# A recurrence computed in place in PSUM, and a feed-forward that ends tile by tile

## What was changed

In `states`, the turned inputs, the scans' results and one of the products of the turning back stay in PSUM (`bu`); only the other product (`cross`) lies in SBUF, and the buffer `turned` is gone. The second feed-forward takes its last two chunks out of the loop: after chunk 14 both ups of chunk 15 come first, then the down of the first half of chunk 14 and that of chunk 15 accumulate in banks 4 to 7 with one addition for both, and the second half of both accumulates in banks 0 to 3. There, each output tile signals as it is done, and is added, squared (ScalarE) and scaled by its column (ScalarE) by itself; TensorE's sum over the partitions takes two tiles of squares, the total of tiles 0 to 6 and tile 7. At the end VectorE multiplies pairs of tiles by the row; for two pairs GpSimd adds to x, for the other two the product goes to PSUM and VectorE adds it.

```diff
@@ def multiply_unit
+                if tile_done is not None and o < len(outs) - 1:
+                    ins.then_inc(tile_done, 1)
...
@@ def states
                             step.done(tt(cross, bu, sin2, ALU.mult))
                             step.done(tt(bu, bu, cos2, ALU.mult))
-                            step.done(tt(turned[:, 0, :, :], bu[:, 0, :, :], cross[:, 1, :, :], ALU.add))
-                            step.done(tt(turned[:, 1, :, :], bu[:, 1, :, :], cross[:, 0, :, :], ALU.subtract))
+                            step.done(tt(bu[:, 0, :, :], bu[:, 0, :, :], cross[:, 1, :, :], ALU.add))
+                            step.done(tt(bu[:, 1, :, :], bu[:, 1, :, :], cross[:, 0, :, :], ALU.subtract))
                             for j in range(4):
                                 mag = MAG4[:, l, 4 * ct + j:4 * ct + j + 1].to_broadcast([P, NC])
                                 for r in range(2):
-                                    step.done(dve.tensor_tensor_scan(cross[:, r, j, :], mag, turned[:, r, j, :], 0.0,
+                                    step.done(dve.tensor_tensor_scan(bu[:, r, j, :], mag, bu[:, r, j, :], 0.0,
                                                                      ALU.mult, ALU.add))
-                            step.done(tt(bu, cross, cos2, ALU.mult))
-                            step.done(tt(turned, cross, sin2, ALU.mult))
+                            step.done(tt(cross, bu, sin2, ALU.mult))
+                            step.done(tt(bu, bu, cos2, ALU.mult))
                             last = slice(0, NC - 1)
-                            step.done(tt(xo[:, 0, :, 1:NC], bu[:, 0, :, last], turned[:, 1, :, last], ALU.subtract))
-                            sx.done(tt(xo[:, 1, :, 1:NC], bu[:, 1, :, last], turned[:, 0, :, last], ALU.add))
+                            step.done(tt(xo[:, 0, :, 1:NC], bu[:, 0, :, last], cross[:, 1, :, last], ALU.subtract))
+                            sx.done(tt(xo[:, 1, :, 1:NC], bu[:, 1, :, last], cross[:, 0, :, last], ALU.add))
...
@@ ffn2, SyncE: order of the loads and stores
+                        load_chunk(last - 1, last_u - per, 0)
                         for n in range(2):
-                            load_down(chunks - 1, total - 2 + n, 0, n)
+                            load_up(last, last_u + n, 0, n)
+                        for n in range(4):
+                            load_down(last - 1 + n % 2, last_u + ups + n, 0, n // 2)
...
                         for kt in range(0, KD, 2):
-                            sp.wait_ge(x_done, 3 * (kt // 2) + 2)
-                            sp.wait_ge(x_done_odd, kt // 2 + 1)
+                            if kt % 4 == 0:
+                                sp.wait_ge(x_done_odd, kt // 4 + 1)
+                            else:
+                                sp.wait_ge(x_done, kt // 4 + 1)
                             sp.dma_start(out[:, kt:kt + 2, :], x[:, kt:kt + 2, :]).then_inc(out_done, 16)
...
@@ ffn2, GpSimd
-                        for kt in range(1, KD, 2):
-                            pool.wait_ge(x_done, 3 * (kt // 2) + 3)
-                            pool.tensor_tensor(x[:, kt, :], x[:, kt, :], sums[:, kt, :], ALU.add).then_inc(x_done_odd, 1)
+                        for kt in range(0, KD, 4):
+                            pool.wait_ge(pair_scaled, kt // 4 + 1)
+                            pool.tensor_tensor(x[:, kt:kt + 2, :], x[:, kt:kt + 2, :], sums[:, kt:kt + 2, :], ALU.add)\
+                                .then_inc(x_done_odd, 1)
...
@@ ffn2, TensorE
-                        go_down(chunks - 1, total - 2, 0, 0, (chunks - 1) % 2, False)
-                        go_down(chunks - 1, total - 1, 0, 1, (chunks - 1) % 2, False)
-                        pe_sum(pe, sq, SUM_BANK, square_sum, 2)
+                        chunk(last - 1, last_u - per, 0, (last - 1) % 2)
+                        for n in range(ups):
+                            go_up(last, last_u + n, 0, n, last % 2, False)
+                        pe.wait_ge(hid_lo_done, last)
+                        pe.wait_ge(down_free, 2 * (last - 1))
+                        down(last_u + ups, 0, (last - 1) % 2, stop=False)
+                        pe.wait_ge(hid_lo_done, last + 1)
+                        down(last_u + ups + 1, 0, last % 2, start=False)
+                        pe.wait_ge(th_done, last + 1)
+                        down(last_u + ups + 2, 0, (last - 1) % 2, bank=0, stop=False)
+                        down(last_u + ups + 3, 0, last % 2, bank=0, start=False, tile_done=down_tile)
+                        pe.wait_ge(square_sum, 2)
+                        pe.wait_ge(squares, 2 * KD)
+                        pe_sum(pe, sq[:, 0:KD:KD - 1, :], SUM_BANK, n_sq=2)
                         pe_spread(pe, rstd, SPREAD_BANK, rstd_done, 1)
...
@@ ffn2, ScalarE
                         for kt in range(KD):
-                            if kt % 4 == 0:
-                                act.wait_ge(down_free, 2 * chunks - 1 + kt // 4)
+                            if kt < 4:
+                                act.wait_ge(down_free, 2 * last - 1)
+                            else:
+                                act.wait_ge(tile_added, kt - 3)
                             act.activation(sq[:, kt, :], sums[:, kt, :], ACT.Square).then_inc(squares, 1)
+                            act.activation(sums[:, kt, :], sums[:, kt, :], ACT.Identity, scale=scale[:, 8 + kt:9 + kt], bias=0.0)\
+                                .then_inc(out_scaled, 1)
...
@@ ffn2, VectorE
-                        for n in range(2):
-                            add_down(total - 2 + n, 0, n)
-                        dve_add_squares(dve, step, sq, KD, 1)
+                        chunk(last - 1, last_u - per, 0, (last - 1) % 2, True)
+                        chunk(last, last_u, 0, last % 2, False)
+                        add_down(last_u + ups + 1, 0, 0)
+
+                        def add_square(kt):
+                            dve.wait_ge(squares, KD + kt + 1)
+                            (Count(dve, square_sum, 1) if kt == KD - 2 else step).done(
+                                tt(sq[:, 0, :], sq[:, 0, :], sq[:, kt, :], ALU.add))
+
+                        for kt in range(1, 4):
+                            add_square(kt)
+                        added = Count(dve, tile_added)
+                        for kt in range(4, KD):
+                            if kt < KD - 1:
+                                dve.wait_ge(down_tile, kt - 3)
+                            else:
+                                multiplied(dve, total - 1)
+                            added.done(tt(sums[:, kt, :], sums[:, kt, :], ps[:, kt - 4, :], ALU.add))
+                            if kt > 4:
+                                add_square(kt - 1)
                         dve_mean(dve, SUM_BANK, 1, cm)
                         dve.wait_ge(spread, 2)
-                        xd = Count(dve, x_done)
-                        for kt in range(KD):
-                            xd.done(stt(sums[:, kt, :], sums[:, kt, :], scale[:, 8 + kt:9 + kt],
-                                        ps[:, SPREAD_BANK, :], ALU.mult, ALU.mult))
-                            if kt % 2 == 0:
-                                xd.done(tt(x[:, kt, :], x[:, kt, :], sums[:, kt, :], ALU.add))
+                        dve.wait_ge(out_scaled, KD)
+                        ready, xd = Count(dve, pair_scaled), Count(dve, x_done)
+                        row = ps[:, SPREAD_BANK, :].unsqueeze(1).to_broadcast([P, 2, T])
+                        for kt in range(0, KD, 4):
+                            ready.done(tt(sums[:, kt:kt + 2, :], sums[:, kt:kt + 2, :], row, ALU.mult))
+                            there = ps[:, 2 * (kt // 4):2 * (kt // 4) + 2, :]
+                            step.done(tt(there, sums[:, kt + 2:kt + 4, :], row, ALU.mult))
+                            xd.done(tt(x[:, kt + 2:kt + 4, :], x[:, kt + 2:kt + 4, :], there, ALU.add))
```

More of the change, by code:

```diff
@@ L218, in rest_unit, with multiply_unit @@
                 .then_inc(lo_done[s], 1)
-        def multiply_unit(pe, u, outs, rhs, first, last, turn0=0, only=None, ready=None, between=None):
+        def multiply_unit(pe, u, outs, rhs, first, last, turn0=0, only=None, ready=None, between=None,
+                          tile_done=None):
             s, turn = place(u, turn0)
@@ L462, in build @@
         x_done_odd = sem("x_done_odd")
+        down_tile = sem("down_tile")
+        tile_added = sem("tile_added")
+        out_scaled = sem("out_scaled")
+        pair_scaled = sem("pair_scaled")
         spilled = sem("spilled")
@@ L548, in mixer1 @@
                 cross = scr[:, 0:2 * T].rearrange("p (r j c) -> p r j c", r=2, j=4)
-                turned = scr[:, 2 * T:4 * T].rearrange("p (r j c) -> p r j c", r=2, j=4)
                 v1, v2 = ga[:, 2, :], ga[:, 3, :]
@@ L1674, in ffn2 @@
             peeled = 2
-            n_rounds = (chunks - peeled) // 2
+            n_rounds = (chunks - peeled - 2) // 2
```

(33 more changed lines are left out.)

## The program it belongs to

```python
def s5_ssm(u, a_re, a_im, b_re, b_im, c_re, c_im, d, log_dt):
    ...
    lam_bar = jnp.exp(lam * dt)
    bu = jnp.einsum("blgh,gph->blgp", uf.astype(jnp.complex64), b_bar)
    ...
    _, states = lax.associative_scan(combine, (a_elems, bu), axis=1)
    y = jnp.einsum("blgp,ghp->blgh", states, c_c).real
    y = y + d.astype(jnp.float32).reshape(SSM_GROUPS, SSM_GROUP) * uf
```

```python
        h = rms_norm(x, pre_norm2[l]) * (1.0 + sc2) + sh2
        f = jnp.square(jax.nn.relu(h @ w_ff1[l])) @ w_ff2[l]
        x = x + g2 * rms_norm(f, post_norm2[l])
    return x
```

## Baseline

| | |
|---|---|
| time, median of 3 (lowest to highest) | 2807.41 us (2806.69 to 2809.19) |
| the profiled execution's own time | 2811.51 us, span 2809.4 us |
| busy share of the span | TensorE 94%, VectorE 54%, GpSimd 40%, ScalarE 33% |
| mean granted clock of TensorE | 0.96 |
| all 64 scans of the recurrences (line 1193), VectorE | 52.1 us busy |
| last squares (line 1828), ScalarE, 128x512 | 2.19 us for four |
| one addition of two 128x512 tiles in x (line 1890), alone | 0.69 us |
| first of the last eight multiplications (line 1887) | starts at 2793.76 us of the span |
| an output transfer of 512 KB | 2.8 us from issue to landing (median of 4) |

### Its profile

The page is one execution under the profiler, slowest core; times in us unless marked ns, Lnnn a source line. Parts: engine busy times, 40 slices in busy tenths (PEclk is TensorE's granted clock), DMA queues, the critical chain, the costliest instruction groups (busy, mean ns, idle before and its releaser), DMA issues. The chain is left out here.

```text
span 2809.4 us, 32426 instructions
## 1 busy us (share of the span) xinstructions
PE 2639.8 (94%) x12732; PEld 2093.6 (75%) x12732; DVE 1503.7 (54%) x1800; ACT 921.3 (33%) x1306; POOL 1126.3 (40%) x507
## 2 busy tenths in 40 slices
PE   6999999999999999999999999599999998799995
PEld 5777778788888777778788888487776676588884
DVE  7995435743344896535663333498645654533334
ACT  4332443322223332343322222343234533322221
POOL 3333334344443424334354443178822233344442
PEclk9999999999999999999999999799999989799997
DMA  5222223343334212222333432222211102232221
GB/s 157 67 61 80 75 75 98 100 155 120 119 105 145 76 53 76 79 74 84 113 120 129 133 127 90 88 90 76 90 53 49 50 30 90 75 97 91 90 90 38
DMA packets 226618, 253.39 MB, mean 90 GB/s; under 512 B 9024, under 2 KB 202944, under 8 KB 226240
## 3 DMA queue, kind: packets, MB, share of 16 engines
q1 hardware_dynamic: 226176, 251.18, 28.5%
q10 hardware_dynamic: 320, 0.52, 0.1%
HBM read 246.96 MB, written 4.19 MB: 89 GB/s over the span
## 5 line engine op out<-in xcount | busy, mean ns | idle before, releaser
L217 POOL TENSOR_TENSOR sb_w_lo<-sb_raw,sb_w_hi 128x1024 fp32r<-128x1024 f32 x404 | 989.1, 2459 | 1424.4 <-ACT sb_w_hi L212 1422.4
L238 PE MATMUL ps<-sb_a_hi,sb_w_hi 128*128 128x512 f32 x1472 | 607.0, 412 | 36.0 <-POOL sb_w_lo L217 18.2
L212 ACT ACTIVATE sb_w_hi<-sb_raw 128x1024 fp32r<-128x1024 f32 x404 | 422.9, 1056 | 620.2 <-PE ps L240 540.9
L239 PE MATMUL ps<-sb_a_lo,sb_w_hi 128*128 128x512 f32 x1472 | 589.8, 401 | 0.0
L240 PE MATMUL ps<-sb_a_hi,sb_w_lo 128*128 128x512 f32 x1472 | 588.7, 400 | 0.0
L238 PE MATMUL ps<-sb_b_hi,sb_w_hi 128*128 128x512 f32 x960 | 382.9, 399 | 8.1 <-PEq L189 4.3
L238 PEld LDWEIGHTS ps<-sb_a_hi,sb_w_hi 128*128 128x128 f32 x1472 | 281.8, 191 | 135.0 <-issue 31.1
L240 PE MATMUL ps<-sb_b_hi,sb_w_lo 128*128 128x512 f32 x960 | 381.4, 397 | 0.0
L239 PE MATMUL ps<-sb_b_lo,sb_w_hi 128*128 128x512 f32 x960 | 381.3, 397 | 0.0
L240 PEld LDWEIGHTS ps<-sb_a_hi,sb_w_lo 128*128 128x128 f32 x1472 | 281.2, 191 | 69.3
L239 PEld LDWEIGHTS ps<-sb_a_lo,sb_w_hi 128*128 128x128 f32 x1472 | 281.9, 191 | 65.2 <-issue 2.4
(11 more groups left out here) (338 smaller groups left out, 2921.0 us busy)
## 6 DMA issues: line engine op xcount, KB each, us to landing
sb_raw<-in_w_in_dram SPq DMA_DIRECT2D x148, 512.0 KB, 3.7
sb_raw<-in_w_ffn_in_dram SPq DMA_DIRECT2D x88, 512.0 KB, 5.2
sb_raw<-in_w_ff_dram SPq DMA_DIRECT2D x64, 512.0 KB, 3.7
sb_ada<-in_w_ada_dram SPq DMA_DIRECT2D x48, 512.0 KB, 4.2
sb_raw<-in_w_ffn_out_dram SPq DMA_DIRECT2D x44, 512.0 KB, 3.6
sb_raw<-in_w_mix_o_dram SPq DMA_DIRECT2D x16, 512.0 KB, 3.4
sb_raw<-in_w_conv_o_dram SPq DMA_DIRECT2D x8, 512.0 KB, 3.5
sb_raw<-in_w_attn_o_dram SPq DMA_DIRECT2D x8, 512.0 KB, 3.5
```

What stands on the lines that cost most here:

```text
L212: act.activation(w_hi[:, s, :], raw[:, s, :], ACT.Copy).then_inc(hi_done[s], 1)
L217: pool.tensor_tensor(w_lo[:, s, :], raw[:, s, :], w_hi[:, s, :].bitcast(F32), ALU.subtract)\
L238: pe.matmul(out, wh, hi, start=first and i == 0, stop=False)
L239: pe.matmul(out, wh, lo, start=False, stop=False)
```

## Timing with the edit

Run time went down by 1.3%.

| | before | after |
|---|---|---|
| time, median | 2808.3 us (4 executions) | 2772.68 us (4 executions, 2767.31 to 2776.59) |
| ratio | | 0.9871, 95% interval 0.9857 to 0.9886 |
| span of the profiled execution | 2809.4 us | 2774.8 us |
| TensorE busy / mean granted clock | 2639.8 us / 0.96 | 2628.9 us / 0.965 |
| VectorE busy | 1503.7 us | 1464.5 us |

The kernel became 35.6 us faster, where about 21 were forecast. Both profiled executions are slow ones of their kernels (2811.51 us before, 2776.59 after); their spans are 34.6 us apart.

What follows compares the result with a forecast made beforehand. TensorE is busy nearly throughout, so only shortening its waits or the tail behind its last product counts. Mixers -9 and feed-forward's end -11.5, together -20.5 us, and something for the clock's dip: about 2786 us, range 2779 to 2795.

Steps and rivals of the forecast that it cites:

- The scans in PSUM: State-space recurrences: all scans take about 424 ns; with the two multiplies some 4 us less in each of eight recurrences.
- The gain of the mixers: State-space mixers: TensorE's two waits on the recurrence's last subtraction, 8.6 us, and perhaps 1 us of follow-up waits go: -9.
- The end of the feed-forward: Second feed-forward's end: waits, path to the sum, larger sum, wide operations and joint last transfers together give -11.5 us.
- The two waits, 4.8 us together: Last three downs of the second feed-forward: waits for additions of the halves, 2.43 and 2.38 us, go: -4.8.
- The way from the last product to the sum over the partitions: Second feed-forward's end: 7.54 us becomes about 1.7, with only an addition (0.69) and a square (0.55) remaining: -5.8.
- Six wide VectorE operations in place of twelve: After the spread row: six operations of 1.23 us replace 11.6 us, -4.0; last two transfers issued together, estimated +1.3.
- The sum over twice the matmuls: Second feed-forward's sum over partitions: twice the eight matmuls that took 1.86 us: +1.8.
- the lower clock in the last down products: Second feed-forward's last downs: the clock's dip may go too; not counted in the sum, only "something for the dip".
- The opposite case: Whole kernel: becomes slower; chance 0.03.

Runs made afterwards that it cites:

- the four other traces: Kernel before with only the recurrence changed, 2787.72 us; changed kernel with recurrence as before, 2792.53; with seven idle multiplies per mixer's first recurrence, 2787.0; with scans reading SBUF, 2792.25.

## Looking back

### Why the direction was right and the size wrong

The change made the kernel 35.6 us faster, 2808.3 to 2772.7 us (ratio 0.9871); the forecast was 21 us faster, 2786 us with a range from 2779 to 2795. The main cause of the outcome, 21.4 of the 35.6 us when it is the only thing changed, is the recurrence in PSUM: its scans no longer stand still beside GpSimd (427 to 429 ns, 424 to 2553 before), TensorE no longer waits for it (11.2 us before), and TensorE's granted clock, which fell to 0.50 at each of those four waits, stays at 1.00 there. The rest comes from the end of the second feed-forward, which gave 16.5 us when it was the only thing changed.

**The scans in PSUM: right.** The forecast had scans of 424 ns at best and 814 in the mean, took it that all would need about 424 in PSUM, and expected VectorE to save some 4 us in each of the eight recurrences. No row of before shows a scan in PSUM, so the 424 there, on which its 9 us for the mixers rest, was the author's estimate; with the recurrence alone in PSUM the scans took 428, and VectorE saved 4.1 us in the mean (24.7 us in the scans, 8.4 in the two multiplies behind them). What made the scans slow was GpSimd, and the timeline of the kernel before shows it. In the first recurrence the eight scans fill 11.80 us, in just the stretch where GpSimd adds without a pause (108.24 to 118.06 us):

```profile
108.24 2.41 POOL L626 TENSOR_TENSOR sb_b_hi<-sb_b_hi 128x1024 f32<-128x1024 f32 x1 [12.53 <-ACT sb_b_hi L863]
108.38 11.80 DVE L1193 TENSOR_TENSOR_SCAN sb_b_hi<-sb_cols,sb_b_hi 128x128 f32<-128x128 f32 x8
110.61 7.45 POOL L217 TENSOR_TENSOR sb_w_lo<-sb_raw,sb_w_hi 128x1024 fp32r<-128x1024 f32 x3
```

The changed kernel has the same additions at the same place, and the scans take 3.67 us:

```profile
108.19 2.41 POOL L632 TENSOR_TENSOR sb_b_hi<-sb_b_hi 128x1024 f32<-128x1024 f32 x1 [12.53 <-ACT sb_b_hi L869]
108.34 3.67 DVE L1199 TENSOR_TENSOR_SCAN ps<-sb_cols,ps 128x128 f32<-128x128 f32 x8
110.56 7.14 POOL L217 TENSOR_TENSOR sb_w_lo<-sb_raw,sb_w_hi 128x1024 fp32r<-128x1024 f32 x3
```

With the scans' data read from SBUF again and only their output left in PSUM, they took 432 to 2661 ns and the kernel 2792.25 us, 19.6 more than the changed one; so it is the second input in SBUF that makes a scan wait (the first, the broadcast magnitude, lies in SBUF in all of these kernels). The longest scan of before, 2553 ns against 424 at best, has 2.13 us on top, no more than one GpSimd operation of 2.4 us. The third recurrence of before is the counterpart of the first. GpSimd stands idle during its scans, which take 3.64 us; the two multiplies behind them, whose inputs both lie in SBUF, run beside its next operations and take 3.40 and 3.31 us (1.23 and 1.22 in the first recurrence, where GpSimd had ended at 118.06 us):

```profile
184.06 3.64 DVE L1193 TENSOR_TENSOR_SCAN sb_b_hi<-sb_cols,sb_b_hi 128x128 f32<-128x128 f32 x8
187.73 3.40 DVE L1195 TENSOR_TENSOR ps<-sb_b_hi,sb_trig 128x1024 f32<-128x1024 f32 x1
191.16 3.31 DVE L1196 TENSOR_TENSOR sb_b_hi<-sb_b_hi,sb_trig 128x1024 f32<-128x1024 f32 x1
...
187.64 2.40 POOL L626 TENSOR_TENSOR sb_b_hi<-sb_b_hi 128x1024 f32<-128x1024 f32 x1 [10.85 <-ACT sb_b_hi L863]
189.99 6.74 POOL L217 TENSOR_TENSOR sb_w_lo<-sb_raw,sb_w_hi 128x1024 fp32r<-128x1024 f32 x2
```

A scan in place in PSUM costs 4 ns more than the fastest from SBUF (428 against 424).

**The gain of the mixers: the step that failed.** The forecast took VectorE's saving as hidden except for 8.6 us of TensorE's waits and perhaps 1 us of what follows; it put this down as 9 us, though the two make 9.6, and it counted nothing for TensorE's clock in the mixers. In the traces the mixers became 10.1 and 12.8 us shorter, 22.9 together. Two things were missed. First, there were two further waits of TensorE, 1.3 us each, on VectorE's next steps; they went with the others when the recurrence alone was moved to PSUM, and make 11.2 us of waits. In the kernel before:

```profile
PE ps L675 <- DVE sb_b_lo L1207: 2.6, 2, 1.3
```

Second, and larger, the granted clock. The windows of the kernel before (the stretch, its length, then TensorE's busy us; granted clock third from the end), round the 3.7 us wait at 120 us, the 1.3 us wait at 169 us, and the second mixer's waits of 4.9 us at 983 us and 1.3 us at 1034 us:

```profile
105.00:125.00 20.00, 16.30 (x124) 12.55 (x123) 19.41 (x18) 6.89 (x8) 9.82 (x4) 0.99 0.27 79
125.00:135.00 10.00, 10.00 (x93) 7.47 (x92) 8.57 (x11) 4.34 (x8) 2.35 (x1) 0.85 0.19 55
165.00:185.00 20.00, 18.63 (x166) 15.43 (x168) 19.28 (x22) 7.79 (x13) 5.69 (x3) 0.83 0.29 79
980.00:1000.00 20.00, 15.12 (x114) 10.73 (x115) 17.91 (x23) 5.30 (x9) 3.87 (x2) 0.83 0.27 80
1030.00:1050.00 20.00, 18.63 (x169) 15.33 (x168) 19.24 (x23) 7.87 (x12) 5.31 (x2) 0.83 0.28 79
```

and of the kernel after (in the second mixer's two windows its clock was 1.00 as well):

```profile
105.00:125.00 20.00, 20.00 (x196) 15.73 (x195) 14.50 (x23) 8.52 (x11) 11.85 (x5) 1.00 0.27 80
125.00:135.00 10.00, 9.93 (x90) 8.22 (x89) 9.59 (x13) 6.64 (x9) 0.47 (x1) 1.00 0.19 53
165.00:185.00 20.00, 19.93 (x170) 16.16 (x167) 19.24 (x23) 7.42 (x10) 10.25 (x4) 1.00 0.16 47
```

For the first mixer that is 0.2 + 1.5 + 3.4 = 5.1 us of clock (length of the window times what is missing to 1.00, which counts a low clock inside a wait as well and so is an upper bound) beside 5.0 us of waits: 10.1, and 10.1 was measured. For the second it is 6.8 us, of which 1.4 fell inside the wait, beside 6.2 of waits: 11.6 without the double count, and 12.8 was measured. Counted over the whole mixers in windows of about 5 us, and with TensorE's busy time only, the low clock cost 10.5 and 10.1 us before and 5.9 and 3.3 after, 11.4 us less. So of 22.9 us about 11 were waits and about 11 the clock, some 10 of them directly behind the waits. That the clock followed the waits, and did not fall by chance, was tested: with 8.8 us of VectorE work without use put into the first recurrence of each mixer of the changed kernel, TensorE waited 8.9 us again, the clock fell to 0.78 in the 10 us behind the first wait and to 0.69 in the 10 us from 980 us round the end of the second, it stayed at 1.00 where no wait had come back, and the kernel took 2787.0 us, 14.3 more (13.6 of it in the mixers by the trace). Behind or within each of the four waits on the recurrence in the kernel before, the clock fell to 0.50 (from about 124.6, 172.4, 984.8 and 1035.8 us on); but not every wait cost this, as the last section shows.

**The end of the feed-forward: two terms off, too small by 5 us.** The forecast had 11.5 us; with the end alone changed the kernel gained 16.5 by the medians (interval 10 to 21, which holds the forecast too) and 16.3 in the trace. The two waits, 4.8 us together, of the last down products for the additions that empty their banks are gone, as forecast. The way from the last product to the sum over the partitions became 1.70 us from 7.54, as forecast, in part by luck: the addition and the square that the forecast named make 1.24 us, and its "about 1.7" has no row for the rest. Six wide VectorE operations in place of twelve, with the last two transfers issued together, gave 2.7 us behind the root, as forecast: the last addition to x ended 7.5 us after the first multiply (11.6 before), and 5.5 us passed from there to the end (4.0 before). Two terms were off. The sum over twice the matmuls was to cost 1.8 us more; with the end alone changed it took 1.92 for 16 where 8 had taken 1.86. The clock differed: TensorE came to this sum after 1.7 us of idling at a granted clock of 1.00, and before after 7.5 us at 0.50. In the profiled execution of the whole change the clock fell to 0.50 about 1 us into the sum, which took 2.78. And the lower clock in the last down products, which the forecast left out as uncertain, was worth 1.7 us: in this window of the kernel before it is 0.91, and in the corresponding stretch after, 2730 to 2753 us, it is 1.00.

```profile
2762.00:2781.00 19.00, 13.96 (x51) 10.22 (x50) 4.71 (x3) 2.19 (x4) 2.12 (x1) 0.91 0.00 1
```

The rest of the 5 us, about 1, is clock in the first 20 us of this stage (0.70 before, 0.75 with the end alone changed, 0.72 after the whole change), which the change does not touch and which differs between runs.

**The opposite case did not come.** The forecast gave a slower kernel a chance of 0.03. A scan so much slower in place in PSUM that each recurrence ends later would have been a way to it; in place it took 428 ns, where the mean of before was 814.

The clock also falls where TensorE does not wait. In the third block of the changed kernel, from 1990 to 2050 us, the granted clock was 0.83 with TensorE busy throughout; the kernel before has the like (0.66 from 2020 to 2040 us), and the four other traces have it too (0.86 to 0.91 from 1990 to 2050 us). The timeline shows what TensorE did there: sums over the partitions, made of matmuls of a single column (1995.10 to 2005.50 us and 2032.09 to 2041.98 us after), and the clock went from 1.00 to 0.50 in the midst of each. One of them before, in which the clock fell at 2022.4 us:

```profile
2019.80 11.23 PE L268 MATMUL ps<-sb_ones,sb_m_conv 128*128 128x1 f32 x64
```

A share of busy time alone therefore does not tell what the clock will be.

What stays open: in this profiled execution the third block was 4.7 us longer than before. Between two roots of the block, 2067.79 to 2308.20 us before and 2042.46 to 2288.88 after, the stretch is 6.0 us longer, and the low clock in TensorE's busy time cost 17.2 us instead of 12.1 (12.2 to 14.1 in the four other traces), so it is mostly clock. Why it differs between executions no run shows; that it is part of the scatter of 9 us between the four executions after is argued. Nor was it separated how much of the fall behind a wait is due to the small matmuls beside it; without the waits the same small matmuls ran at 1.00.

### What to carry to other kernels

When TensorE is busy nearly throughout, look, for each of its waits, at what the granted clock does in the 10 to 20 us behind it, read from the windows: here 11 us of waits were worth 23, and where 8.9 us of waits were put back they cost 13.6. It is no fixed price, and some waits cost nothing more (the granted clock stayed at 1.00 behind the 2.38 us wait at 2772.5 us of the kernel before). When a VectorE instruction's longest time is several times its median, lay GpSimd's timeline beside it; the scan whose second input was moved from SBUF to PSUM was out of GpSimd's way (427 to 429 ns, where it had been 424 to 2553), and a scan in place in PSUM cost only 4 ns for it.

### What was not expected of the hardware

- A wait of only 1.3 us of TensorE cost 3.4 us of clock, more than the wait (0.83 over the 20 us from 165 us, in which it lies; the low part, 0.50, begins 2 us behind the wait); the 3.7 us wait in the same mixer cost 1.7 us.
- Not every wait was followed by a lower clock. Behind the 2.38 us wait of the kernel before at 2772.5 us it stayed at 1.00 for the whole down product. One wait of 2.05 us, in both kernels the same (at 1151.5 us before, 1127.9 us after), was followed by a clock of 1.00 before and of 0.66 after:

```profile
1155.00:1160.00 5.00, 5.00 (x22) 4.01 (x22) 3.54 (x5) 1.99 (x6) 2.39 (x1) 1.00 0.08 10
...
1130.00:1135.00 5.00, 5.00 (x22) 3.89 (x23) 4.65 (x6) 1.54 (x2) 2.36 (x1) 0.66 0.00 0
```

- Eight 128x512 matmuls took 4.11 us behind the 3.7 us wait and 2.32 us without it, a ratio of 1.77 (the granted clock was 0.50 from 125.0 to 127.5 us of the first, 1.00 in the second):

```profile
124.20 4.11 PE L684 MATMUL ps<-sb_u,sb_b_lo 128*128 128x512 f32 x8 [3.70 <-DVE sb_b_lo L1199]
```

- Sixteen matmuls with one column took 1.92 us at a granted clock of 1.00 (after 1.70 us of idling), eight took 1.86 at 0.50 (after 7.54).
